# Decay row sums of a state-space scan, made once and spread over partitions by K=32 matmuls; an expert gather in two halves

## The chip, the cores and the metric

The kernel runs on 1 core of one Trainium2 chip. The metric is the device time of one execution in microseconds (us). TensorE is called PE below, VectorE is DVE, ScalarE is ACT, GpSimd is POOL, and SP is the queue that issues the large weight transfers.

## What is computed

One layer over 256 latent and 256 context tokens of width 1024: a modulated norm, one input projection, two mixers side by side (a gated linear attention, GLA, and a state-space scan, SSD, each in both directions), an output projection, and a mixture of 32 experts of which each token uses 4. The two places that matter here, cut from the reference:

```python
# SSD, per direction and head: decays between tokens j -> i
a = dt32 * A
acum = jnp.cumsum(a, axis=2)
seg = jnp.exp(jnp.where(mask, acum[:, :, :, None] - acum[:, :, None], -jnp.inf))
y_diag = jnp.einsum('bnijg,bnijgr,bnjgrp->bnigrp', cb, seg, xdt)
...
# experts: the tokens of a block are gathered, and go through one expert
xb = h_pad[toks]
gu = xb @ w_gate_up[e] + b_gate_up[e]
...
y = ((up + 1.0) * glu) @ w_down[e] + b_down[e]
```

## The kernel before

Each engine has its program written out by hand, and semaphores join them; nothing is reordered by a scheduler. Matmuls are f32, and the trace records each as two MATMUL instructions, except transposes, which are one each. The work comes in three parts.

**The front, to about 281 us.** Modulation, input projection, convolution, GLA, then the SSD scan. The SSD has 8 heads `h` and two directions `d`, so 16 pairs `i = 2h + d`. For each pair the kernel needs the running sum of the decays `a_tm` along the tokens, with the same row on all 128 partitions. `row_sums(i)` makes it with three matmuls whose stationary operand is one column of `a_tm` spread to 128x128 and whose moving operand is a triangle or ones (L969, L971), into one of four PSUM banks in turn. ACT takes the sum against the column sums `acol` (`seg_arg`, L627), then the exponential (`seg_exp`, L632); DVE multiplies by a mask (`seg_mult`, L1449); PE uses it (`ssd_out(h)`, L1004, six matmuls of 64 columns). There are four `seg` buffers, so `seg_arg(i)` for `i >= 4` waits until `ssd_out` has read the pair four back. PE's order there: the sums for pairs 0 to 3, the chunk states (L983), the carried part (L991), and then for each `h` the two row sums for head `h+2`, followed by `ssd_out(h)`. `acol_sums` (L839 to L848) makes the column sums much earlier, between two pieces of the input projection (`tm_item`, L826).

**The output projection and the router**, L1031 to about 335 us.

**The experts, from about 340 us.** `job(j)` runs 64 token slots through one expert; there are 34 jobs here, since two experts take two jobs each. PE's order in a job: bias (L1055), gate and up projections (L1139, 32 matmuls), the scatter of the previous job's output (L1118), transposes of the gate table (L1148), transposes of the activation (L1152, which waits for DVE's L1603 to L1610), the gather of the next job's tokens (L1096, four matmuls, two 64-row halves of the output at a time), bias (L1158), half of the down projection (L1169), transposes of the gathered tokens (L1105), and the other half. DVE copies the transposed activation (L1615) for L1169, and the gathered rows (L1589) for L1105. The ring of weights in SBUF holds one expert, 12 MB in six pairs of slots. SP loads pair `i` of expert `e` when the last job of expert `e-1` has used pair `i`:

```python
last = sp.value_load(int_last(e - 1), min_val=0, max_val=NJ - 1)
for i in range(NPAIR):
    sp.wait_ge(S["moe_used"], NPAIR * last + (i + 1))
    expert_unit(i, g, d)
```

`misc_begin(i)` hands out PSUM banks 2 and 7 in turn to small results, and waits until the result two before has been read.

Of the kernel before, what the change touches and what calls it, by code (L numbers as in the profile page):

```python
# [70 lines left out]
def bc(ap, shape):  # L71
    return ap.to_broadcast(shape)
# [41 lines left out]
def layer_kernel(nc, A, out):  # L114
    with ExitStack() as ctx:
# [79 lines left out]
        cs = sb("cs", KC * 32).rearrange("p (k c) -> p k c", k=KC)  # L195
        c_in = sb("c_in", KC * 2).rearrange("p (k c) -> p k c", k=KC)
# [87 lines left out]
        M_GLA = (5, 7, 9, 11)  # L284
        M_X = 13
        X_ORDER = (2, 3, 0, 1)
        M_ST = 17
        M_YOFF = 19
        M_MIXT = (23, 24, 25, 26)
        M_H2T = 27  # L290
# [7 lines left out]
        def rb_bank(i):  # L298
            return bank[(3, 4, 1, 0)[i % 4]]
# [193 lines left out]
        def _(sc):  # L493
# [123 lines left out]
            def seg_arg(i):  # L617
                h, d = divmod(i, 2)
                s, b = seg[i % 4], rb_bank(i)
                sc.wait_ge(S["rb_done"], i + 1)  # L620
                if i == 0:
                    sc.wait_ge(S["o_done"], 2)
                if i >= 4:
                    sc.wait_ge(S["ydiag_done"], (i - 4) // 2 + 1)
                spans = [(0, 0, 256, 0), (256, 128, 256, 1)] if d == 0 else [(0, 0, 128, 0), (128, 0, 256, 1)]
                for x, (to, c0, c1, jt) in enumerate(spans):
                    ins = A_(s[:, to:to + c1 - c0], b[:, c0:c1], ACT.Relu, bias=acol[:, jt, d, h:h + 1], scale=-1.0)  # L627
                    ins.then_inc(S["arg_ready"], 1)
# [92 lines left out]
        def _(pe):  # L721
# [128 lines left out]

            for i in range(3):
                tm_item(i)
# [85 lines left out]
            acol_sums()  # L938
            tm_item(3)
# [16 lines left out]
            def row_sums(i):  # L956

                h, d = divmod(i, 2)
                b = rb_bank(i)
                if i >= 4:  # L960
                    pe.wait_ge(S["arg_ready"], 2 * (i - 3))
                elif i == 0:
                    pe.wait_ge(S["tm_evac"], len(TM))
                tri = (upper, lower)[d]
                a = [bc(a_tm[:, t, d, h:h + 1], [P, P]) for t in range(2)]
                for t in range(2):
                    dst = b[:, t * P:(t + 1) * P]
                    both = t == 1 - d
                    last = mm(dst, a[t], tri, start=True, stop=not both)  # L969
                    if both:  # L970
                        last = mm(dst, a[1 - t], ones, start=False, stop=True)  # L971
                last.then_inc(S["rb_done"], 1)

            pe.wait_ge(S["pt_ready"], 8)
            for i in range(4):
                row_sums(i)
# [39 lines left out]
            for h in range(SH):  # L1016
                for i in (2 * h + 4, 2 * h + 5):
                    if i < 2 * SH:
                        row_sums(i)
# [71 lines left out]
            def gather(j):  # L1091

                pe.wait_ge(S["s_ready"], j + 1)
                for t in range(2):
                    for half in range(2):
                        last = mm(bank[3][64 * half:64 * half + 64, :], S_j[:, t, :],  # L1096
                                  h2[:, t, 512 * half:512 * half + 512], start=(t == 0), stop=(t == 1))
                last.then_inc(S["gather_done"], 1)
# [9 lines left out]
            gather(0)  # L1108
# [15 lines left out]
            def job(j, first=False):  # L1124
# [24 lines left out]
                last.then_inc(S["sgt_done"], 1)  # L1149
                pe.wait_ge(S["act_ready"], j + 1)  # L1150
# [3 lines left out]
                gather(j + 1)  # L1154
# [36 lines left out]
        def _(v):  # L1191
# [193 lines left out]
            misc_read(V.tensor_copy(acol.rearrange("p t d h -> p (t d h)"), misc_wait(M_ACOL)[:, 0:64]))  # L1385
            mults(0)
# [333 lines left out]
```

## Time and profile before

| | |
|---|---|
| time before, median of 3 runs | 1315.37 us (1315.21 to 1316.35) |
| time of the profiled execution | 1316.99 us |
| its span | 1315.2 us |
| busy: PE / DVE / ACT / POOL | 93% / 30% / 12% / 4% |
| output projection's first matmul | 281.52 us |
| first expert matmul (L1139) of job 0 | 339.64 us |
| chain that ended last, by engine | PE 62%, DMA 29%, DVE 6% |

The span is that of the instructions on the chip; the execution's own time is 1.8 us more. Times within the trace are from the span's start. The granted clock of PE is given as a share of full speed: 1.00 is 2.4 GHz and 0.50 is 1.2 GHz.

### The profile page before, as it was taken

How to read it: one execution, taken by the hardware profiler on the slowest of the kernel's cores; microseconds unless marked ns; L12 is line 12 of the kernel's file. 1: busy time of each engine (PE TensorE's matmuls, PEld its weight loads, DVE VectorE, ACT ScalarE, POOL GpSimd, SP SyncE). 2: the span in 40 equal slices, each digit the busy share in tenths (PEclk: the TensorE clock that was granted, in tenths of full speed). 3: DMA queues.
4: the chain of work that ended last, by engine and by line, in shares of the span. 5: the costliest groups of instructions: out<-in, count | busy, mean ns of one | idle time of the engine just before them, and what ended most of it. 6: DMA issues, size and time to landing. Idle time of an engine off the chain costs nothing.

```text
span 1315.2 us, 15080 instructions
## 1 busy us (share of the span) xinstructions
PE 1229.2 (93%) x5720; PEld 517.4 (39%) x5721; DVE 400.7 (30%) x839; ACT 155.5 (12%) x261; POOL 49.3 (4%) x71
## 2 busy tenths in 40 slices
PE   5999999988999999999999999999999999999995
PEld 1334888864333333333333333333333333333331
DVE  2294331635622223222232222222222222322224
ACT  2221211532100000000010000000100000100001
POOL 4000000116000000000000000000000000000000
PEclk9889999888999999999999999999999999999999
DMA  9946412324599949999999999999997799999993
GB/s 338 415 158 266 182 65 97 132 69 192 216 420 429 429 166 429 429 428 427 430 429 428 428 429 430 428 429 429 429 429 334 324 430 429 427 429 430 427 427 156
DMA packets 39560, 454.17 MB, mean 345 GB/s; under 512 B 5657, under 2 KB 7769, under 8 KB 10257
## 3 DMA queue, kind: packets, MB, share of 16 engines
q1 hardware_dynamic: 37328, 447.77, 81.2%
q0 software_dynamic: 2208, 6.09, 1.5%
q8 instruction: 15, 0.25, 0.1%
q14 instruction: 9, 0.07, 0.0%
HBM read 452.77 MB, written 1.06 MB: 345 GB/s over the span
## 4 chain that ended last, share of the span: by engine, by line
PE 62%; DMA 29%; DVE 6%; issue 2%; ACT 1%; SPq 1%; DVEq 0%; ACTq 0%
DMA ring<-in_w_gate_up 27%; PE bank L1139 25%; PE bank L1169 11%; PE bank L777 6%; PE bank L826 5%; PE bank L1096 3%; DMA ring<-in_w_mod 2%; PE bank L1031 2%; PE bank L734 2%; PE bank L1004 1%; PE bank L1152 1%; PE bank L1105 1%; DVE sS L1610 1%; DVE sS L1607 1%; DVE sS L1604 1%
## 5 line engine op out<-in xcount | busy, mean ns | idle before, releaser
L1139 PE MATMUL bank<-ring,fB 128*64 128x512 f32 x2176 | 478.9, 593 | 19.4 <-DMA ring<-in_w_gate_up 18.0
L1139 PEld LDWEIGHTS bank<-ring,fB 128*64 128x64 f32 x2176 | 153.5, 137 | 324.8 <-issue 275.1
L1169 PE MATMUL bank<-ring,modrow 128*64 128x512 f32 x1088 | 246.7, 595 | 0.0
L1603 DVE TENSOR_SCALAR fB<-bank 128x512 f32<-128x512 f32 x34 | 23.5, 692 | 417.8 <-PE bank L1139 417.8
L1169 PEld LDWEIGHTS bank<-ring,modrow 128*64 128x64 f32 x1088 | 75.0, 136 | 134.0 <-issue 127.3
L694 ACT ACTIVATE sS<-fB 128x512 f32<-128x512 f32 x34 | 21.4, 631 | 894.0 <-DVE fB L1603 894.0
L777 PE MATMUL bank<-hA,ring 128*128 128x512 f32 (+1 forms) x192 | 70.9, 527 | 0.0
L1118 PE MATMUL bank<-modrow,fB 64*128 64x512 f32 x280 | 69.6, 615 | 0.8 <-DVE modrow L1623 0.8
L1096 PE MATMUL bank<-cB,fB 128*64 128x512 f32 x280 | 67.8, 605 | 1.0 <-DVE fB L1574 1.0
L826 PE MATMUL bank<-ring,hA 128*128 128x256 f32 x256 | 60.6, 399 | 0.0
L1593 DVE COPY fB<-bank 128x512 f32<-128x512 f32 x35 | 24.2, 692 | 101.5 <-PE bank L1105 101.5
L826 PEld LDWEIGHTS bank<-ring,hA 128*128 128x128 f32 x256 | 50.9, 201 | 8.1 <-issue 0.5
L1623 DVE COPY modrow<-bank 128x512 f32<-128x512 f32 x34 | 23.5, 692 | 98.7 <-PE bank L1169 98.7
L777 PEld LDWEIGHTS bank<-hA,ring 128*128 128x128 f32 x192 | 36.3, 192 | 36.4 <-issue 34.9
L1152 PE MATMUL bank<-ident,sS 128*128 128x128 f32 x136 | 25.5, 310 | 19.0 <-DVE sS L1610 19.0
L1118 PEld LDWEIGHTS bank<-modrow,fB 64*128 64x128 f32 x280 | 24.1, 186 | 45.8 <-issue 44.1
L694 ACT ACT_TABLE_LOAD x32 | 41.1, 1283 | 0.6
L1589 DVE COPY fB<-bank 128x512 f32<-128x512 f32 x35 | 24.2, 692 | 40.5 <-PE bank L1096 40.5
L734 PE MATMUL bank<-ring,cs 128*32 128x512 f32 x192 | 27.5, 693 | 4.3 <-DMA ring<-in_w_mod 4.3
L1105 PEld LDWEIGHTS bank<-ident,fB 128*128 128x128 f32 x140 | 19.4, 208 | 29.3 <-issue 27.6
L1031 PE MATMUL bank<-ring,cB 128*128 128x512 f32 x64 | 29.8, 626 | 0.9 <-ACT cB L646 0.9
L1152 PEld LDWEIGHTS bank<-ident,sS 128*128 128x128 f32 x136 | 19.0, 210 | 27.0 <-DVE sS L1610 27.0
(310 smaller groups left out, 838.1 us busy)
## 6 DMA issues: line engine op xcount, KB each, us to landing
ring<-in_w_gate_up SPq DMA_DIRECT2D x128, 2048.0 KB, 19.6
ring<-in_w_down SPq DMA_DIRECT2D x64, 2048.0 KB, 17.9
ring<-in_w_mod SPq DMA_DIRECT2D x24, 1024.0 KB, 19.8
ring<-in_w_in SPq DMA_DIRECT2D x12, 1024.0 KB, 8.7
ring<-in_w_out SPq DMA_DIRECT2D x4, 1024.0 KB, 8.1
gB<-mod_rows POOLq DMA_DIRECT2D x4, 512.0 KB, 5.6
hA<-in_b_moe POOLq DMA_DIRECT2D x3, 384.0 KB, 8.1
hA<-in_xT SPq DMA_DIRECT2D x1, 1024.0 KB, 6.6
```

The source lines that it names most:

```text
L694: A_(sig, gm, ACT.Sigmoid, scale=ALPHA).then_inc(S["sig_ready"], 1)
L734: last = mm(dst[32 * g:32 * g + 32, :], cs[:, k, :], w[:, 512 * g:512 * (g + 1)], start=(k == 0), stop=(k == KC - 1))
L777: last = mm(b[0:w.shape[2], 0:n], w[:, k, :], hT[:, k, 0:n], start=(k == 0), stop=(k == KC - 1))
L826: last = mm(b[:, 256 * t:256 * (t + 1)], hT[:, k, tokens], w[:, k, :], start=(k == 0), stop=(k == KC - 1))
L1031: last = mm(op_bank(r), mixT[:, k, t * P:(t + 1) * P], w, start=(k == 0), stop=(k == KC - 1), skip_group_check=True)
L1096: last = mm(bank[3][64 * half:64 * half + 64, :], S_j[:, t, :], h2[:, t, 512 * half:512 * half + 512], start=(t == 0), stop=(t == 1))
L1105: last = nc.tensor.transpose(bank[3][:, q * P:(q + 1) * P], xrow[:, d0:d0 + 2 * P - 1:2], ident)
L1118: last = mm(acc(t, half), SGT[rows, t, :], ysb[rows, :], start=first, stop=final, skip_group_check=True)
L1139: last = mm(b[64 * half:64 * half + 64, :], xg[:, k, :], w[:, col + 512 * half:col + 512 * half + 512], start=(first and k == 0), stop=(k ...
L1152: last = nc.tensor.transpose(bank[0][:, q * P:(q + 1) * P], act[:, q:q + 4 * P - 3:4], ident)
L1169: last = mm(bank[2][64 * half:64 * half + 64, :], actT[:, q, 64 * hh:64 * hh + 64], pair(GPAIR + hh)[:, q * 1024 + 512 * half:q * 1024 + 5 ...
L1589: V.tensor_copy(xrow, bank[3]).then_inc(S["xrow_ready"], 1)
```

## The change

`arow_sums` is new: right after `acol_sums`, eight matmuls make the row sums of all 16 pairs at once in transposed form, that is with the pairs on partitions and the tokens along the row. Their output is 32 partitions high (all pairs), and is made four times, in four groups of partitions (0 to 31, 32 to 63, and so on), since pair `i` later reads group `i % 4`. DVE copies the 128x256 result into `arow`, which lies in the buffer `cs` of the modulation, by then unused. `row_pair(h)` takes the place of two calls of `row_sums`: for each of the two pairs, one matmul with K=32, whose stationary operand is one column of the identity spread over 128 columns and whose moving operand is the group's rows of `arow`, 256 columns. The numbers of the small results behind the new one shift by one, so that they swap banks 2 and 7. In the experts, the gather is split: its matmuls for the first 128 tokens stand ahead of the wait for the activation, those for the second 128 behind the activation's transposes.

```diff
+            def arow_sums():
+                b = misc_begin(M_AROW)
+                a = a_tm.rearrange("p t d h -> p (t d h)")
+                for g in range(4):
+                    rows = b[32 * g:32 * g + 32, :]
+                    mm(rows[:, 0:256], a[:, 16 * (g % 2):16 * (g % 2) + 32], mask[g % 2][:, P * (g % 2):P * (g % 2) + 256],
+                       start=True, stop=False, skip_group_check=True)
+                for g in range(4):
+                    near = 1 - g % 2
+                    last = mm(b[32 * g:32 * g + 32, P * near:P * (near + 1)], a[:, 16 * near:16 * near + 32],
+                              upper if g % 2 == 0 else lower, start=False, stop=True, skip_group_check=True)
+                last.then_inc(S["misc_filled"], 1)
...
             acol_sums()
+            arow_sums()
             tm_item(3)
...
+            def row_pair(h):
+                for i in (2 * h, 2 * h + 1):
+                    if i >= 4:
+                        pe.wait_ge(S["arg_ready"], 2 * (i - 3))
+                for i in (2 * h, 2 * h + 1):
+                    g, d = i % 4, i % 2
+                    rows, row = slice(32 * g, 32 * g + 32), 32 * g + SH * d + h
+                    mm(row_sums(i), bc(ident[rows, row:row + 1], [32, P]), arow[rows, :], start=True, stop=True
+                       ).then_inc(S["rb_done"], 1)
+
+            pe.wait_ge(S["misc_read"], M_AROW + 1)
+            pe.wait_ge(S["tm_evac"], len(TM))
             pe.wait_ge(S["pt_ready"], 8)
-            for i in range(4):
-                row_sums(i)
+            row_pair(0)
+            row_pair(1)
...
             for h in range(SH):
-                for i in (2 * h + 4, 2 * h + 5):
-                    if i < 2 * SH:
-                        row_sums(i)
+                if h + 2 < SH:
+                    row_pair(h + 2)
...
                 last.then_inc(S["sgt_done"], 1)
+                gather_first(j + 1)
                 pe.wait_ge(S["act_ready"], j + 1)
                 for q in range(4):
                     last = nc.tensor.transpose(bank[0][:, q * P:(q + 1) * P], act[:, q:q + 4 * P - 3:4], ident)
                 last.then_inc(S["actT_done"], 1)
-                gather(j + 1)
+                gather_second()
...
+            misc_read(V.tensor_copy(arow, misc_wait(M_AROW)[:, 0:256]))
             mults(0)
```

The next listings are PE's program in order (matmuls as written, so that each counts once; output shape in partitions x elements). First, between the column sums and the input projection's next piece. Before:

```order
L846 MATMUL bank<-a_tm,s_upper 128x8 x2
L848 MATMUL bank<-a_tm,mask 128x8
L826 MATMUL bank<-ring,hA 128x256 x32
L886 MATMUL bank<-qv,gB 128x64 x2
L891 MATMUL bank<-qv,gB 128x64 x4
```

And now:

```order
L848 MATMUL bank<-a_tm,s_upper 128x8 x2
L850 MATMUL bank<-a_tm,mask 128x8
L859 MATMUL bank<-mask,a_tm 32x256 x4
L863 MATMUL bank<-mask,a_tm 32x128 x4
L828 MATMUL bank<-ring,hA 128x256 x32
```

Eight matmuls of 32 partitions stand ahead of the projection. Second, the SSD: from the carried part (L991, now L1003) to the output of head 1 (L1004, now L1016). Before:

```order
L991 MATMUL bank<-sS,ring 128x256 x8
L969 MATMUL bank<-mask,a_tm 128x128 x2
L971 MATMUL bank<-mask,a_tm 128x128
L969 MATMUL bank<-mask,a_tm 128x128
L971 MATMUL bank<-mask,a_tm 128x128
L969 MATMUL bank<-mask,a_tm 128x128
L1004 MATMUL bank<-hA,pB 128x64 x6
```

And now (`cs` holds the row sums):

```order
L995 MATMUL bank<-cB 128x256 x8
L1003 MATMUL bank<-sS,ring 128x256 x8
L981 MATMUL bank<-cs,ident 128x256 x2
L1016 MATMUL bank<-hA,pB 128x64 x6
L981 MATMUL bank<-cs,ident 128x256 x2
L1016 MATMUL bank<-hA,pB 128x64 x6
```

Six matmuls of 128 columns between two heads' outputs became two of 256. Third, a job of the experts, from the scatter (L1118, now L1134) to the down projection (L1169, now L1186). Before:

```order
L1118 MATMUL bank<-modrow,fB 128x512 x4
L1148 MATMUL bank<-ident,fB 128x128 x2
L1152 MATMUL bank<-ident,sS 128x128 x4
L1093 REGISTER_ALU
L1096 MATMUL bank<-cB,fB 64x512 x4
L1158 MATMUL bank<-pB,fB 64x512 x2
L1169 MATMUL bank<-ring,modrow 64x512 x8
```

And now:

```order
L1134 MATMUL bank<-modrow,fB 128x512 x4
L1164 MATMUL bank<-ident,fB 128x128 x2
L1109 REGISTER_ALU
L1104 MATMUL bank<-cB,fB 64x512 x2
L1169 MATMUL bank<-ident,sS 128x128 x4
L1104 MATMUL bank<-cB,fB 64x512 x2
L1175 MATMUL bank<-pB,fB 64x512 x2
L1186 MATMUL bank<-ring,modrow 64x512 x8
```

The gather's four matmuls (L1096) stand as two and two around the activation's transposes.

## Rows read from the trace of the kernel before

**Rows 1.** The page's DMA row: busy tenths in 40 equal slices of the span.
```profile
DMA  9946412324599949999999999999997799999993
```

**Rows 2.** SP's issues in order of time, after its long wait: start, duration, queue, line.
```profile
481.63 10.73 SPq L371 DMA_DIRECT2D ring<-in_w_gate_up  x4
```

**Rows 3.** Chain that ended last, two expert jobs: start, duration, what.
```profile
478.01 13.76 PE bank L1139 x64
...
505.56 13.76 PE bank L1139 x64
```

**Rows 4.** Chain, in the projection around the column sums, and earlier modulation matmuls.
```profile
86.79 1.85 PE bank L734 x16
...
140.19 14.01 PE bank L826 x64
...
161.44 16.01 PE bank L826 x64
```

**Rows 5.** Chain, SSD ahead of the loop over heads.
```profile
237.72 0.45 PE bank L969 x4
...
240.40 3.46 PE bank L983 x16
243.85 0.88 PE bank L991 x4
244.81 0.70 DVE hA L1434
```

**Rows 6.** DVE in order of time, the copies of the chunk states, then heads' masks.
```profile
242.26 0.69 DVE L1426 COPY sS<-bank 128x512 f32<-128x512 f32 x1
243.89 0.69 DVE L1426 COPY sS<-bank 128x512 f32<-128x512 f32 x1 [0.94 <-PE bank L983]
...
257.62 2.18 DVE L1459 SCALAR_TENSOR_TENSOR ring<-ring,stat,gnrow 128x128 f32<-128x128 f32 x8
259.72 0.55 DVE L1449 TENSOR_TENSOR pB<-pB,cB 128x384 f32<-128x384 f32 x1
```

**Rows 7.** Chain, the loop over heads.
```profile
253.82 0.50 PE bank L969 x4
...
255.94 2.45 PE bank L1004 x12
...
261.06 1.39 PE bank L1004 x12
...
264.32 1.57 PE bank L1004 x12
...
267.76 1.57 PE bank L1004 x12
```

**Rows 8.** Stretches: length, busy PE, PEld, DVE, ACT, POOL, granted clock, DMA, GB/s.
```profile
261.10:274.75 13.65, 10.29 (x85) 9.58 (x85) 5.20 (x9) 8.43 (x24) 0.00 (x0) 1.00 0.00 0
254.30:261.00 6.70, 6.70 (x35) 6.70 (x33) 3.43 (x11) 4.95 (x12) 0.00 (x0) 0.50 0.01 2
274.80:284.90 10.10, 10.10 (x37) 8.03 (x38) 3.61 (x6) 3.06 (x11) 2.18 (x4) 0.50 0.15 42
...
250.85:254.20 3.35, 1.93 (x17) 1.93 (x18) 2.24 (x7) 1.00 (x3) 0.00 (x0) 1.00 0.00 0
```

**Rows 9.** PE in order of time, parts of two expert jobs.
```profile
579.90 3.60 PE L1169 MATMUL bank<-ring,modrow 128*64 128x512 f32 x16
583.43 0.75 PE L1105 MATMUL bank<-ident,fB 128*128 128x128 f32 x4
...
603.78 0.44 PE L1148 MATMUL bank<-ident,fB 128*128 128x128 f32 x2
604.77 0.75 PE L1152 MATMUL bank<-ident,sS 128*128 128x128 f32 x4 [0.56 <-DVE sS L1610]
605.45 1.94 PE L1096 MATMUL bank<-cB,fB 128*64 128x512 f32 x8
```

**Rows 10.** DVE in the same job: the copy of the transposed activation.
```profile
605.56 0.69 DVE L1615 COPY modrow<-bank 128x512 f32<-128x512 f32 x1 [0.51 <-PE bank L1152]
```

More of the change, by code:

```diff
@@ L195, in layer_kernel @@
         cs = sb("cs", KC * 32).rearrange("p (k c) -> p k c", k=KC)
+        arow = cs.rearrange("p k c -> p (k c)")
         c_in = sb("c_in", KC * 2).rearrange("p (k c) -> p k c", k=KC)
@@ L283, in layer_kernel @@
         M_ACOL = 4
-        M_GLA = (5, 7, 9, 11)
-        M_X = 13
+        M_AROW = 5
+        M_GLA = (6, 8, 10, 12)
+        M_X = 14
         X_ORDER = (2, 3, 0, 1)
[L287 to L290, printed above, removed]
+        M_ST = 18
+        M_YOFF = 20
+        M_MIXT = (24, 25, 26, 27)
+        M_H2T = 28
         def in_item_bank(i):
@@ L296, in op_bank, with row_sums @@
             return bank[(3, 4, 1, 0)[r]]
-        def rb_bank(i):
-            return bank[(3, 4, 1, 0)[i % 4]]
+        def row_sums(i):
+            return bank[(3, 4, 1, 0)[i % 4]][:, 0:T]
         FM = [("gk", 0, True)] + [("xbc", m, m < 6) for m in range(8)] + [("k", 0, True), ("k", 1, True),
@@ L618, in seg_arg @@
                 h, d = divmod(i, 2)
-                s, b = seg[i % 4], rb_bank(i)
+                s, b = seg[i % 4], row_sums(i)
                 sc.wait_ge(S["rb_done"], i + 1)
@@ L954, in _ @@
             x_t(3)
[L956 to L972, printed above, removed]
+            def row_pair(h):
[9 more added lines that the diff above has]
+            pe.wait_ge(S["tm_evac"], len(TM))
             pe.wait_ge(S["pt_ready"], 8)
-            for i in range(4):
-                row_sums(i)
+            row_pair(0)
+            row_pair(1)
             for d in range(2):
@@ L1089, in acc, with gather_tokens, gather_first, gather_second @@
                 return bank[4 + 2 * t + half]
-            def gather(j):
-                pe.wait_ge(S["s_ready"], j + 1)
[L1094 to L1098, printed above, removed]
+            def gather_tokens(t):
+                for half in range(2):
+                    last = mm(bank[3][64 * half:64 * half + 64, :], S_j[:, t, :],
+                              h2[:, t, 512 * half:512 * half + 512], start=(t == 0), stop=(t == 1))
+                return last
+            def gather_first(j):
+                pe.wait_ge(S["s_ready"], j + 1)
+                gather_tokens(0)
+            def gather_second():
+                gather_tokens(1).then_inc(S["gather_done"], 1)
             def gather_turn(j):
@@ L1106, in gather_turn @@
                 last.then_inc(S["xT_done"], 1)
-            gather(0)
+            gather_first(0)
+            gather_second()
             gather_turn(0)
@@ L1153, in job @@
                 last.then_inc(S["actT_done"], 1)
-                gather(j + 1)
+                gather_second()
                 pe.wait_ge(S["sgt_ready"], j + 2)
```

## The prediction, as put on record before the changed kernel ran

> **What bounds the kernel now.** I read the page's DMA row first, then SP's issues, then the chain that ended last through the experts, and last the SSD stretch of the front engine by engine. The DMA row [rows 1] is at 9 from the twelfth slice on but for three dips: the fifteenth slice (4), where the expert with two jobs holds its weights and SP waits, the two slices at 7, where the second such expert does, and the end. So most experts go at the speed of their weights, and a shorter job gains nothing there. What does count: SP restarts at 481.63 [rows 2], 3.62 us after the second job of the first such expert began at 478.01 [rows 3], as soon as its first pair is used. That moment is reached by PE alone, job after job, each 505.56 - 478.01 = 27.55 us [rows 3], from the first expert matmul at 339.64. Everything before 481.63 therefore moves the end one for one: the front, and the tails (all after the gate and up projections) of (478.01 - 339.64) / 27.55 = 5 jobs. One more tail lies ahead of the second restart, and one is the last job's. Seven tails count, not 34.
>
> In the front, PE is the chain around the column sums [rows 4] and into the SSD [rows 5]. Then it passes to DVE, and in the loop over heads it goes round PE, ACT and DVE with a period of 267.76 - 264.32 = 3.44 us, of which PE's L1004 is 1.57 [rows 7]. The row sums of the next head stand in the 1.87 us in which PE waits: from head 2 on they are hidden today.
>
> **The new sums (`arow_sums`).** Eight matmuls, sixteen recorded, in four groups of 32 columns of the array. The nearest row is L734, 16 recorded in four such groups, 512 columns, in 1.85: 0.116 each [rows 4]; so 8 x 0.058 + 8 x 0.029 = 0.69. To that comes the change of tile shape. From full to narrow: L1152's four transposes start at 604.77 and the gather at 605.45, 0.68 later, of which four of 128 columns take 0.45 [rows 5, 9]: 0.23. Back: L1169 starts at 579.90, its 16 at 13.76 / 64 = 0.215 end at 583.34, and the transposes start at 583.43: 0.09 [rows 3, 9]. Sum 1.0, all on PE's chain. The clock is low there (L826's 64 take 16.01 where they took 14.01 [rows 4]), but if it rises when it does now, work put in ahead costs its full-speed time. Bounds: 0.7 (no switch), and 3.0, if nothing runs side by side (64 of 256 columns take 14.01 [rows 4], 0.219 each: 8 x 0.219 + 8 x 0.11 + 0.32). DVE's added copy is needed much later, and DVE's other work there is for scores that PE takes up only after the projection's 16 us [rows 4]: nothing.
>
> The Trainium skill (TensorEngine Tiling (Array Packing), Key Properties) says that changing the tiling mode drains TensorE; the 0.23 and 0.09 agree. By that rule alone each added switch is a loss; the sums here go by the rows.
>
> **The first four pairs.** 24 recorded of 128 columns, 237.72 to 240.40, 2.68 us, become 8 of 256: 8 x 0.219 = 1.75 one after another, 0.44 if all four row groups run together, plus 0.32. PE is 0.6 to 1.9 earlier, but DVE's first copy of the states does not wait for PE (242.26 [rows 6]); only the second does, 0.94. L991 can start at 242.26 + 0.69 + 0.05 = 243.0 instead of about 243.8 [rows 5]. Gain 0.7; bounds 0 and 0.94.
>
> **Head 0 to head 2.** Today this is PE: row sums from 253.82 to 255.94, head 1, row sums again, head 2 at 261.06. With two matmuls for six, DVE is next: L1459 (257.62, 2.18), then the mask at 259.72, 0.55 [rows 6], so that head 2 starts at 260.3. The matmuls overlap a little, so I take 0.6 off; bounds 0 and 0.75.
>
> **The clock, the largest term.** From 261.10 to 274.75 it is 1.00, with PE busy 10.29 of 13.65 us [rows 8]. From 250.85 to 254.20 PE was busy 1.93 of 3.35, then it fell to 0.50 until about 261. It fell again at 274.8, after the one period in which PE had only its 1.57 of heads' matmuls, and stayed down to 284.9 although PE was then busy 10.10 of 10.10, with 64-column matmuls and transposes [rows 8]. The change takes from each period the 12 recorded matmuls of 128 columns (12 x 0.11 = 1.3) and puts in 4 of 256, at most 4 x 0.219 = 0.88, or 0.44 as pairs side by side. PE would be busy 2.0 of 3.44, as in the stretch before the first fall and unlike 261 to 274. So I expect 1.2 GHz from about 251 to 285 without a break. What it costs: L1004 takes 2.45 instead of 1.39 or 1.57 [rows 7], and it is on the chain: 1.1 a head. Heads 2, 3, 4 and 5 are 4.4. Head 0, today at 1.00, sits behind a longer and emptier wait than now: 1.0. Heads 1, 6 and 7 are low already. The row pairs at half speed, 0.9 to 1.75 plus a switch, fit the 1.87 or miss it by 0.2: 0 to 1.0 in all, taken as 0. The output projection has 3.4 us of low clock at its start (281.5 to 284.9); when it begins later the low part may last from as long to twice that, 0 to 1.7 more; I take 0.6.
>
> The Trainium skill (TensorE: Matmul & The Clock Gate, What's actually happening) says that the throttled state is the default and that activity releases it. Rows 8 agree.
>
> **The gather.** L1148's two transposes end at 603.78 + 0.22 = 604.00; L1152 waits for DVE until 604.77 [rows 9]. Now: switch 0.23, four recorded at 0.215 = 0.86, back 0.09: L1152 starts at 605.18, 0.41 late, and 0.86 of gather is gone behind it: 0.45 a tail. What is late next is the activation's copy: it starts 0.79 after L1152 and takes 0.69 [rows 10], ready at 606.66, when PE still has 0.06 of gather and the bias to do. Taken 0.4. Bounds: 0.13, if every switch costs double, and 0.77, the whole wait. Seven tails: 2.8 (0.9 to 5.4).
>
> **Sum.** +1.0 - 0.7 - 0.6 + 1.0 + 4.4 + 0.6 - 2.8 = +2.9. The profiled execution took 1316.99, so 1319.9; the runs' median is 1.6 below it, so 1315.37 + 2.9 = **1318.3 us**.
>
> **Rivals.**
> 1. The clock stays at 1.00 in the loop. For it: PE's work is more evenly spread than before the first fall, and the K=32 matmuls may count as well as any. Against: the two falls of rows 8. Then +1.0 - 0.7 - 0.6 - 2.8 = -3.1: 1312.3, faster. It decides from the point where fewer than two of the five 1.1 us are paid.
> 2. The clock falls but comes back for two or three heads: about 2.2 less than my sum, 1316.1, no change.
> 3. The clock falls and something else is dear: the sums not side by side (+2.0), or a gather that gains only 0.13 (+1.9), or row pairs that miss their gap (+1.0): about 1320.3. The switches of rows 9 speak for it; L734's four groups speak against the first.
> 4. The gather's gain counts in all 34 jobs: 34 x 0.4 = 13.6 instead of 2.8, 1307.5. Rows 1 are against it: the weights hold the pace.
>
> **Chances.** My forecast 0.57 (its own range 1316.9 to 1320.4), rival 1 0.12, rival 2 0.12, rival 3 0.17, rival 4 0.02. The range reaches from just above rival 1's value to beyond rival 3: 1312.6 to 1321.3. A measurement can tell 0.2%, 2.6 us, from nothing. Slower than 1318.0: rival 3 and 0.34 of my case, 0.51. Within: the rest of my case and rival 2, 0.35. Faster: 0.14.
>
> **What would show it.** In the changed profile: the granted clock 0.50 from about 251 to beyond 285, a period of about 4.5 us between heads, L1016 at about 2.5 for 12 recorded; the output projection about 5.7 later than 281.52; the idle time before the activation's transposes gone, and jobs of 27.1 us until SP's first restart; the second state copy without its 0.94 wait. I am wrong if the loop keeps 1.00, or if the jobs still take 27.5.

## The result and the profile after

| | before | after |
|---|---|---|
| median of 18 runs each | 1316.36 us (1313.14 to 1319.76) | 1318.88 us (1317.11 to 1320.95) |
| profiled execution | 1316.99 us | 1318.60 us |
| its span | 1315.2 us | 1316.8 us |
| mean granted clock of PE | 0.977 | 0.972 |

The ratio after to before is 1.0018, with a 95% interval of 1.001 to 1.0026: slower by 2.4 us (2.5 between the medians). The interval leaves out 1, but the difference is just below the 0.2% that the prediction took for the least that a measurement can tell. The forecast was 1318.3, or 2.9 above the 1315.37 that before had then; over these 18 runs the median of before is 1.0 higher, so of the change itself 2.9 was forecast and 2.4 measured.

The page's DMA row of after shows the same picture as [rows 1], and SP restarts at 484.78 where it was 481.63 [rows 2]:

```profile
DMA  9946412425399949999999999999998799999993
```
```profile
484.78 10.73 SPq L373 DMA_DIRECT2D ring<-in_w_gate_up  x4
```

The chain that ended last (start, duration, what) gives the checkpoints of the front. They answer to [rows 4, 5, 7]:

```profile
161.96 1.01 PE bank L859 x8
162.97 0.43 PE bank L863 x8
163.40 15.83 PE bank L828 x64
...
244.83 1.12 PE bank L1003 x4
...
253.49 2.84 PE bank L1016 x12
...
260.11 2.18 DVE ring L1477 x8
262.29 0.48 DVE pB L1467
262.81 2.83 PE bank L1016 x12
...
267.52 2.84 PE bank L1016 x12
...
281.65 2.83 PE bank L1016 x12
...
287.69 13.79 PE bank L1042 x32
```

L859 and L863 are the new sums; L1016 is a head's output (L1004 before), L1042 the output projection (L1031 before). From head 2 to head 6, 12 recorded matmuls take 2.84 for 1.57, and the heads stand 4.71 us apart for 3.44. The windows of after (length, busy PE, PEld, DVE, ACT, POOL, granted clock, DMA, GB/s) answer to [rows 8]:

```profile
250.00:255.00 5.00, 1.60 (x9) 1.52 (x8) 4.13 (x9) 3.30 (x7) 0.00 (x0) 0.74 0.02 8
255.00:260.00 5.00, 5.00 (x23) 4.23 (x22) 0.37 (x1) 3.16 (x6) 0.00 (x0) 0.50 0.00 0
...
265.00:270.00 5.00, 4.27 (x19) 3.43 (x19) 1.12 (x2) 2.18 (x6) 0.00 (x0) 0.50 0.01 3
...
285.00:290.00 5.00, 5.00 (x24) 3.72 (x23) 2.17 (x4) 1.36 (x3) 2.02 (x4) 0.85 0.08 7
```

The six windows between 255 and 285 all have 0.50: PE ran at 1.2 GHz from about 252 to 287 (0.69 from 252 to 253, 0.74 from 286 to 287), with no break. PE and DVE in order of time show the row sums ahead of the loop (8 recorded, L981), and that the second copy of the states no longer waits (0.94 in [rows 6]; L1444 has no idle time ahead of it):

```profile
239.39 0.71 PE L981 MATMUL bank<-cs,ident 32*128 32x256 f32 x8
240.03 3.72 PE L995 MATMUL bank<-cB 128*128 128x256 f32 x16
```
```profile
244.00 1.28 DVE L1444 COPY sS<-bank 128x512 f32<-128x512 f32 x2
```

In the experts, the chain of after has the tail of a job without a gap. The half gathers (L1104) stand around the activation's transposes (L1169, 0.56 of waiting in [rows 9]):

```profile
605.08 0.37 PE bank L1164 x2
605.45 1.01 PE bank L1104 x4
606.46 0.68 PE bank L1169 x4
607.14 1.01 PE bank L1104 x4
```

Jobs now follow each other every 27.07 us, where it was 27.55 [rows 3].

### The profile page after: what moved, and what is told of

It is laid out like the page before. It is cut to its first block, busy times and chain, and to the rows that moved or that the text cites. A ratio compares the mean times of both kernels' runs of the same rounds, so it can differ in the third digit from the quotient of the medians.

```text
span 1316.8 us, 14991 instructions
## 1 busy us (share of the span) xinstructions
PE 1230.9 (93%) x5672; PEld 508.5 (39%) x5673; DVE 403.4 (31%) x840; ACT 155.6 (12%) x261; POOL 49.3 (4%) x71
## 4 chain that ended last, share of the span: by engine, by line
PE 59%; DMA 35%; DVE 4%; ACT 1%; issue 1%; SPq 0%; DVEq 0%; ACTq 0%
DMA ring<-in_w_gate_up 33%; PE bank L1155 22%; PE bank L1186 9%; PE bank L779 6%; PE bank L828 5%; PE bank L1104 3%; PE bank L1134 3%; DMA ring<-in_w_mod 2%; PE bank L1016 1%; PE bank L1042 1%; PE bank L736 1%; PE bank L1120 1%; PE bank L1169 1%; DMA hA<-in_ctxT 1%; PE bank L743 1%
## 5 line engine op out<-in xcount | busy, mean ns | idle before, releaser
L1186 PE MATMUL bank<-ring,modrow 128*64 128x512 f32 x1088 | 246.7, 595 | 0.0
L1186 PEld LDWEIGHTS bank<-ring,modrow 128*64 128x64 f32 x1088 | 75.1, 136 | 133.9 <-issue 116.6
L1104 PE MATMUL bank<-cB,fB 128*64 128x512 f32 x280 | 75.3, 617 | 1.0 <-DVE fB L1592 1.0
L1134 PE MATMUL bank<-modrow,fB 64*128 64x512 f32 x280 | 70.0, 615 | 0.8 <-DVE modrow L1641 0.8
L1611 DVE COPY fB<-bank 128x512 f32<-128x512 f32 x35 | 24.2, 692 | 101.5 <-PE bank L1120 101.5
L1641 DVE COPY modrow<-bank 128x512 f32<-128x512 f32 x34 | 23.5, 692 | 98.7 <-PE bank L1186 98.7
L1134 PEld LDWEIGHTS bank<-modrow,fB 64*128 64x128 f32 x280 | 24.2, 186 | 46.1 <-issue 44.3
L1633 DVE COPY modrow<-bank 128x512 f32<-128x512 f32 x34 | 23.5, 692 | 30.2 <-PE bank L1169 30.2
L1016 PE MATMUL bank<-hA,pB 128*128 128x64 f32 x96 | 21.5, 410 | 8.9 <-DVE pB L1467 8.9
L1169 PEld LDWEIGHTS bank<-ident,sS 128*128 128x128 f32 x136 | 19.0, 210 | 27.6 <-DVE sS L1628 27.6
L1042 PE MATMUL bank<-ring,cB 128*128 128x512 f32 x64 | 28.0, 595 | 0.9 <-ACT cB L648 0.9
```

The lines of the kernel that those rows point to most:

```text
L1016: last = mm(dst, seg[(2 * h + d) % 4][:, s * P:(s + 1) * P], xdt[:, jt, d, h * HP:(h + 1) * HP], start=(x == 0), stop=(x == 2))
L1042: last = mm(op_bank(r), mixT[:, k, t * P:(t + 1) * P], w, start=(k == 0), stop=(k == KC - 1), skip_group_check=True)
L1134: last = mm(acc(t, half), SGT[rows, t, :], ysb[rows, :], start=first, stop=final, skip_group_check=True)
L1169: last = nc.tensor.transpose(bank[0][:, q * P:(q + 1) * P], act[:, q:q + 4 * P - 3:4], ident)
L1186: last = mm(bank[2][64 * half:64 * half + 64, :], actT[:, q, 64 * hh:64 * hh + 64], pair(GPAIR + hh)[:, q * 1024 + 512 * half:q * 1024 + 5 ...
```

## Where the time went

All numbers are starts of the same work in the two profiled executions. The lag is after less before; the step is what the lag gained or lost since the row above.

| start of | before | after | lag | step | predicted |
|---|---|---|---|---|---|
| column sums (L839 / L841) | 157.37 | 158.35 | 0.98 | 0.98 | ahead of the change: chance |
| first scores behind them | 177.45 | 179.23 | 1.78 | +0.80 | +1.0 |
| carried part, L991 / L1003 | 243.85 | 244.83 | 0.98 | -0.80 | -0.7 |
| head 0 | 252.27 | 253.49 | 1.22 | +0.24 | 0 |
| head 2 | 261.06 | 262.81 | 1.75 | +0.53 | -0.6 + 1.0 |
| head 6 | 274.63 | 281.65 | 7.02 | +5.27 | +4.4 |
| output projection | 281.52 | 287.69 | 6.17 | -0.85 | 0 |
| its end (first 32) | 297.11 | 301.48 | 4.37 | -1.80 | +0.6 |
| router's first transposes | 317.01 | 323.15 | 6.14 | +1.77 | 0 |
| first expert matmul | 339.64 | 345.17 | 5.53 | -0.61 | 0 |
| SP's first restart | 481.63 | 484.78 | 3.15 | -2.38 | -2.0 (five tails) |
| SP's second restart | 1025.60 | 1027.27 | 1.67 | -1.48 | -0.4 (one tail) |
| end of the span | 1315.2 | 1316.8 | 1.6 | -0.1 | -0.4 (one tail) |

The second restart holds one tail (0.48) and 1.0 by which the stretch at the speed of the weights was shorter. The last tail's 0.4 does not show between these two profiles (-0.1).

The -0.61 between the router and the experts was in no term either. There is another stretch at low clock there, of which the prediction says nothing: 0.50 from 317 to 325 in before, from 321 to 329 in after. Relative to the router's work it ended earlier in after, and four recorded matmuls of the projection's second part (L1048, now L1059) take 3.03 for 3.57.

The +1.77 ahead of the router was in no term. It is the two additions of the residual to the first token tile, L1499 before and L1517 after. DVE in order of time, before, with POOL's instructions beside them:

```profile
303.38 2.13 DVE L1499 TENSOR_TENSOR pB<-pB,fB 128x512 f32<-128x512 f32 x1
...
306.82 0.99 DVE L1499 TENSOR_TENSOR pB<-pB,fB 128x512 f32<-128x512 f32 x1
```
```profile
300.90 4.06 POOL L479 TENSOR_TENSOR hA<-hA 32x2048 f32<-32x2048 f32 x1
305.02 2.23 POOL L481 CAST hA<-hA 32x2048 bf16<-32x2048 f32 x1
```

and after, again with POOL's work beside it, which splits the experts' biases into bf16 pieces (L479 and L481, now L481 and L483):

```profile
307.03 0.69 DVE L1515 TENSOR_TENSOR fB<-bank,gB 128x512 f32<-128x512 f32 x1 [10.97 <-PE bank L1042]
307.75 3.90 DVE L1517 TENSOR_TENSOR pB<-pB,fB 128x512 f32<-128x512 f32 x1
...
312.28 1.66 DVE L1517 TENSOR_TENSOR pB<-pB,fB 128x512 f32<-128x512 f32 x1
```
```profile
307.04 4.06 POOL L481 TENSOR_TENSOR hA<-hA 32x2048 f32<-32x2048 f32 x1
311.16 2.23 POOL L483 CAST hA<-hA 32x2048 bf16<-32x2048 f32 x1
```

The addition with both operands in SBUF begins 0.71 after POOL's subtraction and ends 0.55 after it (307.04 + 4.06 = 311.10; 307.75 + 3.90 = 311.65). The other three additions shown end 0.55 or 0.56 after POOL's instruction too (305.51 after 304.96, 307.81 after 307.25, 313.94 after 313.39), so how long one takes is set by when it meets POOL. The two together take 2.44 more than in before, where 0.58 of that was a wait for PE. The multiplication L1515, one operand of which is in PSUM, takes its 0.69 as ever. POOL starts when the heads are done, and so had moved by 6.1; the projection's end had moved by 4.4. The later one met a different piece of the other's work. The Trainium skill (SBUF — State Buffer, SBUF: two separate sides) says that a DVE operation with two inputs in SBUF and a GpSimd operation that reads SBUF contend for one shared pair of ports, which goes to whichever starts first for its whole instruction. The four ends agree.

## The experiments

Each ratio is to runs of before that were taken along with that kernel's, so the median of before differs a little from one to the next (1315.77 to 1316.78); gains in us are worked out from the ratios. "Split" is the gather in two halves, "rows" the new row sums.

**One part alone.** `e1_split` is the kernel before with only the split gather; `e2_rows` is the kernel after with the gather in one piece again:

```diff
-                gather_first(j + 1)
                 pe.wait_ge(S["act_ready"], j + 1)
...
-                gather_second()
+                gather(j + 1)
```

> The kernel before with only the gather split. My account: seven tails count, each shorter by what a job lost between the two traces, 27.55 to 27.07 us, so 7 x 0.48 = 3.4 us faster than before (ratio 0.9974), with the front unchanged. Rival, that every job's tail counts: 34 x 0.48 = 16 us faster. Rival, that the split gains nothing and the change's MoE part was chance of the transfers: 0.

> The changed kernel with the gather in one piece again, so only the row sums are changed. My account: the low clock in the loop over heads (four heads x 1.3), the new sums (0.8 to 1.4) and head 0, less what the state copy and head 2 give back: about 6 us slower than before (ratio 1.0045), granted clock 0.50 from about 251 to 285 us. Rival, that the row sums are about neutral and the loss came from elsewhere (POOL's casts beside DVE's additions at 307 us): under 2 us slower.

Measured: e1_split 1312.45 us, ratio 0.9976 (0.9966 to 0.9986). e2_rows 1321.71 us, ratio 1.0043 (1.0029 to 1.0057). So the split gains 3.2 us (3.4 expected) and the rows cost 5.7 (about 6 expected); together 2.5 slower, and both at once measured 2.4. The chain of e2_rows has the heads at the low clock as after has, with the same 4.71 between them:

```profile
264.85 2.83 PE bank L1016 x12
269.56 2.84 PE bank L1016 x12
```

**The clock held up.** `e3_warm` is the kernel after with 27 matmuls of 128x256 whose result nobody reads, issued in the gaps of the loop over heads. Ahead of head 0 they also wait until their bank has been read:

```diff
+            def warm(n):
+                for _ in range(n):
+                    mm(MISC[(M_YOFF + 2) % 2][:, 0:256], ident, conv[:, 6, 0:T], start=True, stop=True)
...
+                if h == 0:
+                    pe.wait_ge(S["misc_read"], M_YOFF + 3)
+                warm((7, 2, 8, 2, 2, 2, 4, 0)[h])
```

> The changed kernel with matmuls whose results nobody reads (128x256, into a bank that is free) in PE's idle gaps of the SSD loop, 7 ahead of head 0, 8 ahead of head 2, 2 to 4 at the others. My account, that the price of the change is the low clock alone: the clock stays at 1.00 from 250 to 290 us, the heads come at 3.4 us again, and the kernel is 7 to 9 us faster than the changed one, so about 5 us faster than before. Rival, that the period of 4.7 us has another cause (waits of the paired row sums, the K=32 tile switches): the added matmuls change nothing or delay the heads, 0 to 5 us slower than the changed kernel.

Measured: 1310.98 us, ratio 0.996 (0.9946 to 0.9973), 0.58% or 7.6 us below after. PE had more to do, and the front got shorter. The same window of after and of e3_warm:

```profile
251.00:286.00 35.00, 26.99 (x113) 22.68 (x114) 12.94 (x29) 17.37 (x42) 0.00 (x0) 0.52 0.00 0
```
```profile
251.00:286.00 35.00, 34.13 (x192) 25.68 (x191) 16.83 (x38) 21.48 (x55) 2.17 (x4) 1.00 0.12 40
```

From head 2 on the heads are 3.44 apart again, with the K=32 matmuls still there, and the output projection begins at 279.96 for 287.69. From head 0 (253.94 for 253.49) to there it is 8.2 less. Some of that is lost behind it: the first addition beside POOL takes 4.42 for 3.90, and the first expert matmul comes at 338.57 for 345.17, 6.6 earlier. That settles the largest term. The loss is the clock's, not that of the K=32 matmuls themselves. The unread matmuls are not free: head 2 comes 8.81 after head 0, and the chain there goes through 16 recorded ones (3.65), while it comes 8.05 after in e5_split_warm below.

**Is it idleness of PE that costs the clock?** `e4_triple` is the kernel after with each K=32 matmul issued three times:

```diff
-                    mm(row_sums(i), bc(ident[rows, row:row + 1], [32, P]), arow[rows, :], start=True, stop=True
-                       ).then_inc(S["rb_done"], 1)
+                    for _ in range(3):
+                        last = mm(row_sums(i), bc(ident[rows, row:row + 1], [32, P]), arow[rows, :],
+                                  start=True, stop=True)
+                    last.then_inc(S["rb_done"], 1)
```

> The changed kernel with each K=32 matmul issued three times with the same result, so that PE has more to do in each gap but only on a quarter of the array's rows. If any streaming of columns keeps the clock up: 1.00 in the loop, period near 3.4, about 5 us faster than the changed kernel. If matmuls on 32 rows hardly hold it: 0.50 as before, and 12 recorded matmuls at the low clock, about 2.9 us with the switch, do not fit the 1.9 us gap: about 1 us more a head, 5 us slower than the changed kernel.

Measured: 1330.61 us, ratio 1.0103 (1.0086 to 1.0119), 11.2 us above after where about 5 were expected; the profiled span is 12.0 longer than that of after, and the heads stand 6.63 apart for 4.71, with PE the chain from head 0 to head 5. Windows of e4_triple:

```profile
255.00:260.00 5.00, 3.85 (x21) 3.52 (x22) 2.03 (x5) 2.39 (x6) 0.00 (x0) 0.77 0.00 0
260.00:265.00 5.00, 5.00 (x20) 4.03 (x17) 2.66 (x9) 1.63 (x5) 0.00 (x0) 0.50 0.01 3
...
285.00:290.00 5.00, 5.00 (x21) 4.09 (x19) 1.12 (x2) 1.40 (x4) 0.00 (x0) 0.50 0.00 0
```

By the profile PE is busy 5.00 of 5.00 in the six windows from 260 to 290 and the clock stays at 0.50. So it is not enough that PE waits for nothing: filled with more K=32 matmuls the loop stays at 1.2 GHz, filled with the wider ones of e3_warm it keeps 2.4 GHz. Whether the kind of matmul decides or its place (e3_warm has 15 of its 27 ahead of heads 0 and 2) is not settled by these two runs.

**The clock in the kernel before.** `e8_warm` is the kernel before with 14 such unread matmuls, `warm((5, 0, 5, 0, 0, 0, 4, 0)[h])`; `e5_split_warm` has these and the split gather, with the old row sums.

> The kernel before with nothing but the 14 unread matmuls (128x256; five ahead of head 0, five ahead of head 2, four ahead of head 6). It prices what the clock's two low stretches cost the kernel before. Theory: granted clock 1.00 from 250 to 290; heads 1, 2, 6 and 7 save 1.0 to 1.3 each where TensorE is waited for, the output projection ends in 13.8 instead of 15.6; 4 to 6 faster, about 1310.8, ratio 0.9955 to 0.997. Together with the split gather alone it should sum to the fourth kernel of this call. Rival: the heads 0 to 2 wait for DVE anyway, so that only the second stretch pays: 2.5 to 3.5 faster, ratio 0.9975. Rival: no gain, since DVE's additions and POOL's casts end the front anyway: ratio 1.0000.

> The kernel before with the gather split at its token halves and with 14 matmuls whose result nobody reads (128x256, five ahead of head 0, five ahead of head 2, four ahead of head 6 of the scan), its old row sums kept. If the split gather and the clock are separate things, their gains add: the split measured 3.3 us, and the profile of before has the clock at 0.50 only in 254.30 to 261.00 and 274.80 to 284.90, so that holding it up should give back about half of what TensorE does there while it is the one that is waited for: head 1 and head 2 about 1 each, heads 6 and 7 about 1.2 each, and the output projection's first part up to 1.8. Sum 4 to 6, so about 1307 to 1309 where before is at 1315.8, ratio 0.994 to 0.995. Rival: the 14 matmuls cost what they give (5 x 0.11 at the high clock and 0.21 at the low one lie in gaps, but the first may stand ahead of head 0): then it equals the split alone, 1312.5. Rival: the earlier end of the front is eaten by DVE's additions beside POOL's casts: 1309 to 1311.

Measured: e8_warm 1313.38 us, ratio 0.9975 (0.9962 to 0.9989); e5_split_warm 1309.38 us, ratio 0.9949 (0.9931 to 0.9966). Both kernels also have e3_warm's wait ahead of head 0. The two gains, 0.0024 for the split and 0.0025 for the clock, add to 0.0049, and 0.0051 was measured. But e8_warm gained 3.3 where 4 to 6 were expected, although its clock is 1.00 from 250 to 295. Its chain shows where the rest went:

```profile
254.28 1.56 PE bank L1004 x12
...
279.81 13.79 PE bank L1039 x32
...
299.87 3.79 DVE pB L1507
...
315.15 1.10 PE bank L1073 x4
```

Head 0 is 2.0 later here than in before (254.28 for 252.27), from what lies ahead of the change. Counted from head 0, the projection begins 3.7 earlier and takes 13.79 for 15.59, so that 5.5 are gained at its end; but the router's transposes come only 3.9 earlier (315.15 for 317.01), since the addition that took 2.13 before takes 3.79, and the first expert matmul 3.3 earlier (338.31). From 314 to 325 the clock is at 0.50 in e8_warm too. So two rivals of the expectation are true in part: heads 0 to 2 gained only 0.7 of the 2 or more expected, and 1.6 were lost beside POOL. Going by what the unread matmuls give back, the clock costs 7.6 us in after and 3.3 in before; the difference, 4.3, is most of the 5.7 that the rows cost.

**The new sums by themselves.** `e6_arow` is the kernel before with `arow_sums` and its copy, their result unread, and the old row sums:

```diff
             acol_sums()
+            arow_sums()
...
+            misc_read(V.tensor_copy(arow, misc_wait(M_AROW)[:, 0:256]))
```

> The kernel before, gather whole, with the new row sums (12 matmuls and the copy on DVE) added ahead of the output's transposition, their result unread, and the old row sums still made in the scan. It prices the term that the prediction put at +1.0 (0.7 to 3.0). The chain of waits of after shows 1.01 and 0.43, so 1.44 at the clock of 0.50, less some 0.6 by which the low clock's stretch behind it was shorter: this theory expects the scores and all that follows 0.8 to 1.4 later, about 1316.9 where before is at 1315.8, ratio 1.0006 to 1.001, and the scan's clock stays as before, with head 6 at 275.4 to 276.1. Rival: the shift by a microsecond already changes the clock of the scan (it is low from 250 to 285 as in the kernel after): then heads 3 to 5 take 2.84 each for 1.57 and it is 4 to 6 slower, about 1320.5, and the scan's own row sums have nothing to do with the clock. Rival: nothing, the sums lie in a wait: ratio 1.0000.

Measured: 1316.98 us, ratio 1.0003 (0.9989 to 1.0018). Its chain has the sums at the same 1.01 and 0.43 as after:

```profile
163.41 1.01 PE bank L859 x8
164.42 0.43 PE bank L863 x8
...
274.09 1.57 PE bank L1023 x12
```

The 1.44 are plain in the chain, and a cost of 3.0 is excluded for them. The expected 0.8 to 1.4 us lie within the interval of the time and cannot be told there, the less so as the clock from 251 to 286 was 0.90 in this profile and 0.76 in that of before. Heads 2 to 5 run at 1.57 there, so the shift by these sums alone does not bring the clock down: that takes the removal of the old row sums from the loop.

**Which half of the gather hides what.** `e7_whole` is the kernel before with the gather in one piece ahead of the activation's transposes, where the split one begins:

```diff
+                gather(j + 1)
                 pe.wait_ge(S["act_ready"], j + 1)
...
-                gather(j + 1)
```

> The kernel before with its gather of the next job in one piece, but put ahead of the activation's transposition instead of behind it; nothing else is changed. In the tail of a job the gather then starts where the split one starts and ends all of its four matmuls (2.15 as the profile of before has the second half of a tail) before the transposition of the activation. Theory of the prediction: the copy of the gathered rows is what the next job's first transposition waits for, and the other half of the gather hides the activation's copy; with the whole gather ahead, the transposition of the activation stands about 1.2 later, its copy is then uncovered by the gather, and the gain of the split (0.48 a tail, 3.3 in all) falls to between a loss of 0.1 a tail and a gain of 0.1: 1315.0 to 1316.6, ratio 0.9995 to 1.0006. Rival: all that counts is how early the gather is read; then the whole one ahead gains as much as the split one or more (it also has two fewer changes between tile shapes): 3.3 or more, 1312.5 or lower, ratio 0.9975 or lower.

Measured: 1317.42 us, ratio 1.0003 (0.9989 to 1.0018). PE in order of time in its tail:

```profile
605.12 1.94 PE L1096 MATMUL bank<-cB,fB 128*64 128x512 f32 x8
606.99 0.75 PE L1153 MATMUL bank<-ident,sS 128*128 128x128 f32 x4
...
608.52 3.65 PE L1169 MATMUL bank<-ring,modrow 128*64 128x512 f32 x16 [0.45 <-DVE modrow L1615]
```

The wait for the activation is gone, and the down projection waits 0.45 for the activation's copy instead. Its jobs are 422.97 - 395.27 = 27.70 us apart, 0.15 more than before. The split pays because one half covers each of the two waits.

**POOL moved out of DVE's way.** `e9_later` is the kernel after with all of POOL's bias work behind the second normalization, and the two small tables that followed it ahead of it; `e10_best` is e5_split_warm with that move, and `e11_rows_best` is e10_best with the new row sums and the 27 unread matmuls.

```diff
+            pool.wait_ge(S["h2_ready"], 4)
             for src, dst in ((brows[:, 0:2 * FF], gu_bias), (brows[:, 2 * FF:2 * FF + D], down_bias)):
```

> The kernel after with nothing changed but GpSimd's order: the splitting of the experts' biases (12 casts and subtractions, 22 us together, from 298.97 on in the profile of after) waits until all four pieces of the second normalization's result are written, and the two small tables of numbers that stood behind it stand ahead of it. Theory: DVE's additions and multiplications of the second normalization are held up by GpSimd's reads and writes of the same memory: in after they take 3.90, 1.66, 3.68 (two) and 3.93 (two) while GpSimd computes, 13.2 together, where the second token tile of the kernel before, alone, has 0.69 and 0.69 and 0.75 to 1.4 and 1.3. Then the first tile is ready up to 9 earlier, but the second tile's half of the output projection ends at about 318 and sets the end from there: the first expert's matmul, 345.17 in after, comes 3 to 6 earlier, about 1314.5 for 1318.9, ratio to before 0.998 to 0.9995. Rival: the additions are slow for another reason, or what they gain is waited away behind the second tile: no change, ratio 1.0018. Rival: the splitting now runs beside the router's and the ranking's small DVE operations, 328 to 345, and slows these by as much: ratio 1.001 to 1.004.

> The kernel before with the gather split, the 14 unread matmuls that hold the clock, and GpSimd's splitting of the biases behind the second normalization; old row sums. If the gain of the later splitting adds to the other two (0.9949 measured for these), it comes to 3 to 6 less than 1309.4: 1303.5 to 1306.5, ratio 0.990 to 0.993. Rival: the gain is taken by the second token tile, which then waits for its part of the projection: 1308 to 1310, ratio 0.9945 to 0.9955.

> The same as the second kernel of this call, but with the new row sums in place of the old ones, and the unread matmuls that its longer gaps ask for (27). With the clock at 1.00 in both, their difference is what the new row sums are worth when the clock is out of it. By the prediction's own terms: +1.0 for the new sums, -0.7 for the first four pairs, -0.6 for head 0, so -0.3; by the chains of the two kernels already profiled (output projection at 279.96 with the new sums, 279.38 with the old ones) +0.6. This expects +0 to +1.5, ratio 0.0 to 0.0012 above the second kernel's. Rival: at a clock of 1.00 the new sums gain after all, 1 or more below the second kernel.

Measured: e9_later 1327.56 us, ratio 1.0081 (1.0066 to 1.0097); e10_best 1316.30, ratio 1.0002 (0.9992 to 1.0011); e11_rows_best 1317.26, ratio 1.0000 (0.9989 to 1.0011). The first two expectations were wrong; what e9_later's second rival named came true, at 8.3 us above after where it had put up to 3. The first half of the theory held: in e9_later the addition and the scaling and shift of the first tile are short,

```profile
308.99 0.69 DVE L1518 TENSOR_TENSOR pB<-pB,fB 128x512 f32<-128x512 f32 x1
...
314.53 1.42 DVE L1531 SCALAR_TENSOR_TENSOR cB<-pB,stat,gB 128x512 f32<-128x512 f32 x2 [0.27 <-ACT stat L686]
315.98 1.29 DVE L1534 TENSOR_TENSOR cB<-cB,gB 128x512 f32<-128x512 f32 x2
```

and the ranking of the router's output begins at 329.88 for 335.65 in after. But it now stands beside POOL, and most of its small operations, 0.2 each in e8_warm, wait out POOL's instructions one after another:

```profile
333.17 4.09 DVE kxT L1555 x2
337.26 1.96 DVE kxT L1560 x2
```

Not all of them do: a reduction that begins while POOL's cast runs (345.66, 1.03) is as short as ever.

```profile
345.72 0.22 DVE L1574 TENSOR_REDUCE stat<-kxT 128x2 f32<-128x64 f32 x1
```

In e8_warm the ranking ran from 328.79 to 333.57, 4.8 us; here from 329.88 to 347.27, 17.4. What was paid is set by how many DVE operations of the kinds that wait lie beside POOL's long ones, not by their size. e11_rows_best and e10_best, both at a clock of 1.00 in the loop, do not differ (-0.0002, with about 0.0015 to either side): without the clock, the new row sums are worth nothing that these runs can tell. That fits both the prediction's -0.3 and the expected 0 to +1.5, and the 0.75 us that the unread matmuls ahead of head 2 cost e11_rows_best (8.80 from head 0 for 8.05) are in it.

**Half of it moved.** `e12_down_later` is e5_split_warm with only the down projection's half of the bias work moved, behind the ranking; PE's first down projection waits for it:

```diff
+            split_bias(brows[:, 0:2 * FF], gu_bias)
...
+            pool.wait_ge(S["job_tables"], 1)
+            split_bias(brows[:, 2 * FF:2 * FF + D], down_bias)
...
+                pe.wait_ge(S["bias_split"], 2)
```

> The kernel before with the gather split, the 14 unread matmuls that hold the clock (as measured: 0.9949 together), and of GpSimd's splitting of the biases only the second half (the down projection's, seven operations, 9.5 us, from 305.47 to 314.5 in the profile with the unread matmuls alone) moved behind the ranking, to where the table of jobs is written; the first half stays where it was. Theory from the run in which all of it stood behind the normalization: what counts is which DVE operations GpSimd's work lies beside. With the second half away from the second normalization, its scaling and shift of the first token tile take 1.42 and 1.29 instead of 3.68 and 3.93, the first pair of additions stays slow, and the ranking's small operations (0.2 each) stay fast, as nothing of GpSimd's lies beside them. So the first expert's matmul, 337.81 in the run with both gains, comes 3 to 5 earlier: 1304 to 1306.5 where before is at 1316.5, ratio 0.9905 to 0.993. Rival: the second token tile or the router's matmuls set the end, and 1 or less is gained: ratio 0.994 to 0.995. Rival: the second half now lies beside the ranking's wide operations (four of 1.75) or delays the first down projection: slower than 1309.4.

Measured: 1301.72 us, ratio 0.989 (0.9873 to 0.9906), 14.5 us below before and the fastest of all. Its chain:

```profile
297.99 3.66 DVE pB L1517
...
305.36 1.43 DVE cB L1530 x2
306.81 1.29 DVE cB L1533 x2
...
328.73 12.24 PE bank L1155 x56
```

The first addition still takes 3.66, while the scaling and shift take 1.43 and 1.29 for 3.68 and 3.94. The first expert matmul comes at 328.73, 9.1 before that of e5_split_warm (337.81), of which 1.5 had been there already at the first addition (297.99 for 299.44). Expected were 3 to 5. The scaling and shift give 4.9, and 2.7 remain. PE's wait ahead of the router's transposes, 4.20 in e5_split_warm, is gone, and the clock stays at 1.00 from 308 to 340 where it was 0.50 from 314 to 325 in e5_split_warm: the router's 16 recorded matmuls for the first tile take 1.97 for 3.62. That the clock's part is the 2.7 is likely, but no run separates it from the rest. The time itself is 7.8 below e5_split_warm.

## Why the prediction came out, step by step

- **What counts.** Right. SP's restart and the front carried the change; 34 tails did not (rival 4: 13.6 us; the split measured 3.2).
- **The new sums, +1.0.** +0.8 between the profiles, side by side in 1.01 + 0.43 at the low clock. Right.
- **The first four pairs, -0.7.** -0.8, through the second copy of the states, whose wait is gone. Right.
- **Heads 0 to 2, +0.4.** +0.53 from head 0 to head 2, and DVE's L1477 and the mask stand ahead of head 2 as forecast. Both parts were a little small: e5_split_warm takes 8.05 there at a clock of 1.00, 0.7 less than before, and after takes one head's 1.27 more, 9.32. That 0.7 was gained with the old row sums in place, so at 1.00 it needs no change of them. The 0.24 ahead of head 0 (L1003 takes 1.12 for 0.88) was in no term.
- **The clock in the loop, +4.4.** The mechanism was right, e3_warm shows it, and the size too small: +5.27. One argument for it does not hold in general: the prediction went by how little PE would be busy, but in e4_triple PE is busy throughout, from 260 to 290, and the clock stays at 0.50. The prediction also says that rows 8 agree with the Trainium skill (TensorE: Matmul & The Clock Gate, What's actually happening) that activity releases the throttle. They do in that 1.00 follows each of their two stretches at 0.50, in which PE was busy throughout. The K=32 and 64-column matmuls of e4_triple did not release it in those 30 us, and there the measurement decides. I took L1016 at the low clock from head 1 of before, 2.45 [rows 7], whose overlap with other work hid part; it takes 2.84. With it, 2.84 - 1.57 = 1.27 a head, 5.1.
- **The output projection, +0.6.** Wrong in sign. The clock rose before the projection, not in it: head 7 takes 1.50 for 2.45 and the projection 13.79 for 15.59, together about -2.7 (-2.65 between the starts). I let the low stretch move with the projection; it ended at about 287, 2 later than before, while the projection began 6 later. Why it ended there no run shows.
- **DVE beside POOL, no term.** +1.77, and the router's -0.61 behind it. The working asked what is late next on PE and DVE, but not what POOL's start, which hangs on the same last head, would meet.
- **The gather, -2.8.** The mechanism was right and the size a little small: 0.48 a tail for 0.4, seven tails 3.4; measured alone, 3.2.
- **Chance.** 0.98 ahead of the change and 1.0 in the stretch at the weights' speed nearly cancel.

The total, 1318.3 for 1318.9 (+2.9 for +2.4 as a change), is nearer than its terms, and that is luck: an output projection put 3.2 too dear (its sign and head 7) paid for the 0.9 missing in the heads and the 1.8 missing ahead of the router. The chances put half on slower by over 0.2%; the ratio, 1.0018, lies just inside the bound, where they had 0.35.

## What to carry to other kernels

Work in a wait is not free to take away. Here the matmuls that stayed ran at half the clock once others were removed. So look at the granted clock of the stretch before and after, and test with unread matmuls before reworking anything. When a stretch moves, list every engine that starts from it, and ask which instructions will lie beside each other at its new place. A wait that goes may show a second right behind it; cover both, as the two half gathers do.

## What the runs showed of the hardware

- PE can be busy without a break with K=32 and 64-column matmuls and stay at 1.2 GHz (e4_triple, 260 to 290, six windows at 5.00 of 5.00 as the profile records it).
- 27 matmuls of 128x256 that nobody reads kept the clock at 1.00 in the same loop and gave back 7.6 us (e3_warm against after).
- Additions, one-input TENSOR_SCALAR and scans of DVE with all operands in SBUF took until about the end of POOL's running instruction: 3.90 for 0.69 at 128x512 in after, 4.09 for two TENSOR_SCALAR of 128x32 in e9_later that take 0.39 in e8_warm, 1.96 on the chain for two scans there. The large additions end 0.55 or 0.56 after POOL's instruction in before, after, e3_warm, e8_warm and e12_down_later. An operation that reads PSUM did not wait (L1515, 0.69), nor did a reduction (L1574, 0.22 at 345.72 in e9_later, inside POOL's 345.66 to 346.69).
- Four K=32 matmuls of 256 columns in the four row groups, eight as recorded, take 0.64 (239.39 to 240.03), 0.08 each at 1.00.
